# One group's convolution and normalisation split and moved to a later place in the attention of the first two layers

## What was changed

The convolution is made a function. Its first half (the product with the gate `c`, and channels 0 to 127) stays at the end of the projection. The second half (channels 128 to 255) and the gating of both go into the attention phase, behind DVE's copies of the transposed compressed probabilities. Squares, sums, root and reciprocal of this group no longer go with those of groups 2 and 3; they have their own later place on each engine. On PE the group's sums now stand behind the first half of the second weight slot. Its spreading stands between the two `attend` calls, behind a reciprocal that DVE makes after weighting the first branch. DVE scales the group between the second and the third branch, before, ahead of the weighting. The spreading uses PSUM bank 1, before, bank 2.

```diff
+            def convolve(dve, order, ch):
+                z, y = convT[:, 4:6, :], oT[:, 0:2, :]
+                cw = prm(f"conv{l}")
+                if ch == 0:
+                    order(dve.tensor_tensor(z, z, convT[:, 0:2, :], ALU.mult))
+                tap = [cw[:, 3 * ch + j:3 * ch + j + 1] for j in range(3)]
+                order(dve.tensor_scalar(y[:, ch, :], z[:, ch, :], tap[2], None, ALU.mult))
+                for j in (1, 0):
+                    dl = 2 - j
+                    order(dve.scalar_tensor_tensor(y[:, ch, dl:], z[:, ch, :SEQ - dl], tap[j], y[:, ch, dl:],
+                                                   ALU.mult, ALU.add))
+            def gate_convolved(dve):
+                y = oT[:, 0:2, :]
+                return dve.tensor_tensor(y, y, convT[:, 2:4, :], ALU.mult)
...
-                (both halves of the convolution, and the gating, as above)
+                convolve(dve, order, 0)                       # end of the projection, DVE
...
# nsa_out_phase, PE
-                for i in range(3):
+                for i in range(2):
                     mm = sums(i, 2, 2 * i, i == 0)
                 mm.then_inc(*gsum.one())
...
                 turn_cmp(0, 0)
-                pe.wait_ge(*on.at(4))
-                spread_group(2, 2, 0, True)
                 turned_taken(pe, 0)
                 turn_cmp(1, 3)
...
                 rows_half(pe, slots[1], 0, y_banks, fresh=False)
+                sums(2, 1, 0, True).then_inc(*gsum.one())
                 turned_taken(pe, 3)
                 pe.wait_ge(*ready["gate"])
                 attend(0, 0)
-                pe.wait_ge(*on.at(6))
+                pe.wait_ge(*grc.at(2))
+                spread_group(2, 1, 0, True)
+                pe.wait_ge(*on.at(4))
                 attend(1, 2)
                 pe.wait_ge(*fin.at(1))
...
# ACT
-                for i in range(3):
+                for i in range(2):
                     act.wait_ge(*mixed[groups[i]])
                     squares(i)
                 act.wait_ge(*gsum.at(1))
-                act.activation(gr[:, 0:6], PS[:, 2, 0:6], ACT.Sqrt, ...)
+                act.activation(gr[:, 0:4], PS[:, 2, 0:4], ACT.Sqrt, ...)
...
                 split_hi(act, slots[2])
+                act.wait_ge(*mixed[0])
+                squares(2)
+                act.wait_ge(*gsum.at(2))
+                act.activation(gr[:, 4:6], PS[:, 1, 0:2], ACT.Sqrt, ...)
                 act.wait_ge(*nt.at(1))
                 squares(3)
...
# DVE
-                dve.reciprocal(gr[:, 0:6], gr[:, 0:6]).then_inc(*grc.one())
+                dve.reciprocal(gr[:, 0:4], gr[:, 0:4]).then_inc(*grc.one())
...
-                normed(2, 2, 0)
+                convolve(dve, order, 1)
+                gate_convolved(dve).then_inc(*convolved.one())
                 for what, n, q, kk in todo:
                     if what == "mod":
                         mod_sums(dve, order, n, q, kk)
...
                     if br == 0:
                         order(dve.tensor_tensor(O8, src, bc(wgt[:, 0, :], HD), ALU.mult))
+                        dve.wait_ge(*grt.at(2))
+                        dve.reciprocal(gr[:, 4:6], gr[:, 4:6]).then_inc(*grc.one())
                     else:
                         order(dve.tensor_tensor(t8, src, bc(wgt[:, br, :], HD), ALU.mult))
                         ins = dve.tensor_tensor(O8, O8, t8, ALU.add)
                         if br == 1:
                             order(ins)
+                            normed(2, 1, 0)
                         else:
                             ins.then_inc(*fin.one())
```

More of the change, by code:

```diff
@@ L1109, in mix_layer @@
             CONV = {8: 0, 9: 4, 10: 2}
+            def convolve(dve, order, ch):
[12 more added lines that the diff above has]
+                return dve.tensor_tensor(y, y, convT[:, 2:4, :], ALU.mult)
             def proj(blk):
                 nsa_pe, nsa_act, blocks, rotation = nsa_inputs(l, kvcT, QK, VN)
-                pe, act, dve, pool = short_mixers(l, convT, lqT, lkT, lrT, LV, LG, MU, MV, oT, blocks, rotation)
+                pe, act, dve, pool = short_mixers(l, convT, lqT, lkT, lrT, LV, LG, MU, MV, oT, blocks, rotation, convolve)
                 gemm_phase(blk, ("proj", l), token_major, evac, banks=3, split_weights=True,
                            beside=(side_by_side(pe, nsa_pe), side_by_side(act, nsa_act), dve, pool))
-            return proj, lambda blk: nsa_out_phase(blk, l, VN, oT), oT[:, 2:4, :]
+            return proj, lambda blk: nsa_out_phase(blk, l, VN, oT, convolve, gate_convolved), oT[:, 2:4, :]
         def side_by_side(*works):
@@ L1251, in nsa_inputs, with short_mixers @@
             return pe_beside, act_beside, blocks, rotation
-        def short_mixers(l, convT, lqT, lkT, lrT, LV, LG, MU, MV, oT, blocks, rotation):
+        def short_mixers(l, convT, lqT, lkT, lrT, LV, LG, MU, MV, oT, blocks, rotation, convolve):
             S = 8192
@@ L1274, in short_mixers @@
             gw = prm(f"ws{l}").rearrange("p (g t) -> p g t", g=4)
-            cw = prm(f"conv{l}")
             dq = 32 ** -0.5
@@ L1288, in short_mixers @@
             done = sig("short_mixed")
-            state["shorts_mixed"] = {"banks": done.at(2), 2: done.at(2), 3: done.at(1), 0: done.at(3)}
+            state["shorts_mixed"] = {"banks": done.at(2), 2: done.at(2), 3: done.at(1)}
             def pool_beside(pool):
@@ L1396, in dve_beside @@
                 dve.wait_ge(*taken.at(11))
[L1397 to L1406, removed]
+                convolve(dve, order, 0)
             def act_beside(act):
@@ L1501, in short_mixers, with nsa_out_phase @@
             return pe_beside, act_beside, dve_beside, pool_beside
-        def nsa_out_phase(blk, l, VN, oT):
+        def nsa_out_phase(blk, l, VN, oT, convolve, gate_convolved):
             slots, todo = slots_of(("mixed", l))
@@ L1522, in nsa_out_phase @@
             mixed = state.pop("shorts_mixed")
+            convolved = sig("convolved")
+            mixed[0] = convolved.at(1)
             cs, sd, ex, pc, pct, pcs, oc = (sig(n) for n in (
@@ L1662, in _ @@
                 rows_half(pe, slots[2], 0, y_banks, fresh=False)
-                pe.wait_ge(*grc.at(2))
+                pe.wait_ge(*grc.at(3))
                 spread_group(3, 2, 0, True)
@@ L1689, in _ @@
                 act.wait_ge(*gsum.at(1))
-                act.activation(gr[:, 0:6], PS[:, 2, 0:6], ACT.Sqrt, bias=cst("eps"), scale=1.0 / 256).then_inc(*grt.one())
+                act.activation(gr[:, 0:4], PS[:, 2, 0:4], ACT.Sqrt, bias=cst("eps"), scale=1.0 / 256).then_inc(*grt.one())
                 exponentials(0, 1)
@@ L1703, in _ @@
                 split_hi(act, slots[2])
+                act.wait_ge(*mixed[0])
+                squares(2)
+                act.wait_ge(*gsum.at(2))
+                act.activation(gr[:, 4:6], PS[:, 1, 0:2], ACT.Sqrt, bias=cst("eps"), scale=1.0 / 256).then_inc(*grt.one())
                 act.wait_ge(*nt.at(1))
@@ L1707, in _ @@
                     split_hi(act, n)
-                act.wait_ge(*gsum.at(2))
+                act.wait_ge(*gsum.at(3))
                 act.activation(gr[:, 6:8], PS[:, 0, 0:2], ACT.Sqrt, bias=cst("eps"), scale=1.0 / 256).then_inc(*grt.one())
@@ L1829, in _ @@
                     split_lo(dve, n)
-                dve.wait_ge(*grt.at(2))
+                dve.wait_ge(*grt.at(3))
                 dve.reciprocal(gr[:, 6:8], gr[:, 6:8]).then_inc(*grc.one())
```

## The program it belongs to

```python
def short_conv_mixer(h_in, b_gate, c_gate, conv_w):
    z = c_gate * h_in
    y = conv(z, conv_w)            # causal, 3 taps, each channel by itself
    return b_gate * y

def mixer_block(h, ...):
    ... = split_cols(h @ w_in, SPLIT_SIZES)
    outs = stack([short_conv_mixer(...), nsa_mixer(...), gla_mixer(...), gmlp_mixer(...)])
    outs = rms_norm(outs, grp_gain)            # over the 256 channels of each group
    return outs.reshape(B, S, D_MODEL) @ w_o
```

## Where the time went without the edit

| | |
|---|---|
| median of 3 runs | 1518.88 us (1517.07 to 1520.52) |
| profiled execution, its time / span | 1518.78 / 1517.1 us |
| mean granted clock of PE, as a share of 2.4 GHz | 0.988 |
| busy: PE / DVE / ACT / POOL | 95% / 71% / 50% / 27% |
| phase of the change, layer 0 | about 130 to 185 us of the span |
| phase of the change, layer 1 | about 474 to 524 us of the span |

### One profiled run, no edit

One profiled execution on the slowest core, in us unless ns is written; L12 is line 12 of the kernel. 1 busy time (PEld: TensorE's weight loads), 2 busy tenths in 40 slices (PEclk: granted clock), 3 DMA queues, 4 the chain that ended last, 5 costly groups with the idle time before them and its releaser, 6 DMA issues.

```text
span 1517.1 us, 24648 instructions
## 1 busy us (share of the span) xinstructions
PE 1437.3 (95%) x10229; PEld 1329.3 (88%) x10229; DVE 1084.3 (71%) x1448; ACT 762.5 (50%) x1097; POOL 406.7 (27%) x391
## 2 busy tenths in 40 slices
PE   2899899999999999999998899999999999999998
PEld 2888799977899799977998888999889998799987
DVE  5887797799557697799776567776477667565544
ACT  3556465534656465434875346444364444454432
POOL 0221320398121030397000321101419421220022
PEclk9999899999999999999999999999999999999999
DMA  9783659799352469798342025777557656455650
GB/s 392 278 321 118 236 232 350 290 350 346 112 209 84 165 267 347 286 350 330 139 168 98 1 87 215 287 288 261 194 191 283 218 218 226 172 198 219 223 207 28
DMA packets 49502, 340.71 MB, mean 225 GB/s; under 512 B 6640, under 2 KB 7024, under 8 KB 9072
## 3 DMA queue, kind: packets, MB, share of 16 engines
q1 hardware_dynamic: 46224, 333.04, 58.8%
q10 hardware_dynamic: 3168, 6.10, 1.1%
HBM read 338.04 MB, written 1.08 MB: 224 GB/s over the span
## 4 chain that ended last, share of the span: by engine, by line
PE 74%; DVE 10%; POOL 9%; issue 3%; ACT 3%; DMA 1%; SPq 0%; POOLq 0%; DVEq 0%; ACTq 0%
PE PS L592 48%; PE PS L908 14%; POOL acts_hi_lo L890 5%; POOL acts_hi_lo L892 4%; DVE ring L469 2%; DVE weights_hi_lo L458 1%; DVE X L1033 1%; PE PS L957 1%; PE PS L564 1%; DVE spare L771 1%; DVE arena L1030 1%; PE PS L2508 1%; DVE arena L1032 1%; ACT spare L736 1%; DMA X<-in_x_dram 1%
## 5 line engine op out<-in xcount | busy, mean ns | idle before, releaser
L458 DVE TENSOR_TENSOR weights_hi_lo<-ring,weights_hi_lo 128x1024 fp32r<-128x1024 f32 x426 | 550.5, 1316 | 279.1 <-ACT weights_hi_lo L449 278.0
L449 ACT ACTIVATE weights_hi_lo<-ring 128x1024 fp32r<-128x1024 f32 x426 | 444.7, 1058 | 476.4 <-PE PS L592 272.0
L592 PE MATMUL PS<-hi,weights_hi_lo 128*128 128x256 f32 x3456 | 546.2, 282 | 9.9 <-ACT hi L730 8.3
L592 PEld LDWEIGHTS PS<-hi,weights_hi_lo 128*128 128x128 f32 x3456 | 467.7, 189 | 13.0 <-issue 11.1
L908 PE MATMUL PS<-weights_hi_lo,acts_hi_lo 128*128 128x512 f32 x1584 | 377.6, 399 | 3.6 <-DVE heads L1730 2.0
L908 PEld LDWEIGHTS PS<-weights_hi_lo,acts_hi_lo 128*128 128x128 f32 x1584 | 298.4, 189 | 77.1 <-issue 2.7
L890 POOL CAST acts_hi_lo<-arena 128x256 fp32r<-128x256 f32 x142 | 134.3, 946 | 783.4 <-PE PS L908 436.0
L592 PE MATMUL PS<-lo,weights_hi_lo 128*128 128x256 f32 x1728 | 339.3, 281 | 0.0
L592 PEld LDWEIGHTS PS<-lo,weights_hi_lo 128*128 128x128 f32 x1728 | 263.0, 189 | 0.2 <-DVE lo L777 0.2
L469 DVE CUSTOM_DVE_ANT_0 ring<-ring,cond 128x1024 f32<-128x1024 f32 x192 | 253.2, 1356 | 9.7 <-DMA ring<-in_stream_dram 8.7
L892 POOL TENSOR_TENSOR acts_hi_lo<-arena,acts_hi_lo 128x256 fp32r<-128x256 f32 x142 | 170.1, 1198 | 11.4
(11 more groups left out here) (369 smaller groups left out, 1130.7 us busy)
## 6 DMA issues: line engine op xcount, KB each, us to landing
ring<-in_stream_dram SPq DMA_DIRECT2D x313, 1024.0 KB, 4.9
gate_row<-gate_rows_dram ACTq DMA_DIRECT2D x8, 512.0 KB, 3.6
constS<-in_const_dram SPq DMA_DIRECT2D x1, 1856.0 KB, 8.9
cond<-in_rows_dram SPq DMA_DIRECT2D x2, 512.0 KB, 5.2
X<-in_x_dram ACTq DMA_DIRECT2D x1, 1024.0 KB, 9.9
smallS<-in_small_dram SPq DMA_DIRECT2D x1, 883.0 KB, 8.0
out_dram<-X SPq DMA_DIRECT2D x2, 256.0 KB, 2.0
out_dram<-X ACTq DMA_DIRECT2D x2, 256.0 KB, 2.0
```

The source lines that it names most:

```text
L449: act.activation(wsp[:, g % 2, 0, at:at + HALF], ring[:, n % RING, at:at + HALF], ACT.Copy).then_inc(*ready.one())
L458: dve.tensor_tensor(wsp[:, g % 2, 1, at:at + HALF], ring[:, n % RING, at:at + HALF], wsp[:, g % 2, 0, at:at + HALF].bitcast(F32), ALU.subt ...
L592: mm = pe.matmul(o, lhs, rhs, start=k + g + j == 0, stop=k == KD - 1 and j == 2, skip_group_check=True)
```

## On the chip

Change in run time: +0.42%.

The changed kernel is slower: 1525.62 us median (6 runs) against 1519.70 us for the kernel before (6 runs), a ratio of 1.0042 (95% interval 1.0027 to 1.0057). In a later comparison the same pair gave 1.0031 (1.0016 to 1.0045). The time lies above the predicted range, which ended at 1524.5 us.

The account below looks back on a forecast made before the run. It took PE to bound the phase early, DVE late in layer 0 and PE late in layer 1. Plus 1.7 us (layer 0) and 0.4 (layer 1) gave plus 2.1: 1521.0 us, 8 in 10 between 1518.0 and 1524.5.

Parts of the forecast that it names:

- the late loss: Layer 0, late: reciprocal (0.2), spreading (1.1) and second attend (some 4.3 us) delay the last branch to near 173 us, not 169.1.
- That the call would come behind the reciprocal, at the low clock: Layer 0, late: PE's second attend follows DVE's reciprocal and PE's spreading, some 4.3 us at a clock low for most of it.
- its strongest way to the slower side: Clock stays 0.50 through layer 0's second attend (5.3 us) and falls again late in layer 1: about 1523.5 us; slower 0.35.
- The return: Layer 0, products behind the last branch: about 3 us instead of 4.84, because PE has worked before them.
- The early part: Layer 0, up to the first weighting: eight group sums leave PE's chain, about 1.4 us; first weighting ends near 166.1 us.
- Layer 0 as a whole: Whole of layer 0: plus 1.7 us, the early gain already counted.
- Layer 1: Layer 1, late: eight sums return on PE's chain and the spreading now stands in it too, plus 0.4 us.
- the prediction's other way to the slower side: Layer 1, late: PE's clock falls again; together with layer 0's call wholly at 0.50, about 1523.5 us; slower 0.35.

## Review

### Why the prediction was wrong, and where

The main cause of the slowdown is the second attend call of layer 0 on TensorE. The change makes it wait for a reciprocal that VectorE can only give after eight weight sums and the weighting of the first branch. By then TensorE has been idle for 5.1 us and its granted clock is 0.50 (1.2 GHz). The call then takes 5.03 us at that clock, and the last branch waits for it: it ends 7.9 us after the first weighting instead of 2.9. Adding this one wait to the kernel before made it slower by 0.23% (0.10 to 0.37). With the call put back ahead of the wait, and all else of the change kept, 0.12% (0.00 to 0.24) of the slowdown was left. The whole change measured 0.42% (0.27 to 0.57) in one comparison and 0.31% (0.16 to 0.45) in another. The last of these intervals meets that of the call put back, so what that gave back rests on the chain, where the last branch ended 3.9 us after the first weighting and not 7.9, more than on the times.

The mechanism was forecast, but two terms of its sum for layer 0 were mis-sized: the late loss was taken too small, and what would come back behind it too large.

- **That the call would come behind the reciprocal, at the low clock: right.**
- **The late loss was sized too small.** The prediction had the last branch end 3.9 us later; from the first weighting on, the delay was 5.0 us (7.94 against 2.90). Most of the gap is the call: the prediction took 4.3 us, on the guess that the clock is low for most of it only. It was 5.03 us in all four profiles in which it stood behind the reciprocal in layer 0, with the clock at 0.50 to its end, and 5.37 us with the wait alone added. The prediction named this as its strongest way to the slower side, and priced it at 5.3 us.
- **The return was sized too large.** The products behind the call were to take about 3 us instead of 4.84, as TensorE would have worked before them. With the change they took 4.06, 3.70 and 3.95 us in three profiles: the clock was still low when they began. So 0.8 to 1.1 us came back against the profile that the prediction rested on, not 1.8. Against a second execution of the unchanged layer 0, where they took 4.02 us, at most 0.3 us came back. The prediction had taken the price of one execution as that of the kernel.
- **The early part depends on the execution.** The prediction set 1.4 us less for the group sums against about 1.2 us more on VectorE, so that the first weighting would end about when it had, 36.2 us after the first scores. With the change it ended 34.2 to 34.5 us after them in three profiles; with the layer unchanged up to there, 36.3, 35.6 and 34.3. So 0 to 2.1 us were won, and in the execution with 34.3 VectorE's convolution, and not the sums, stood last in the early chain. This is no part of the loss.
- **Layer 0 as a whole: predicted plus 1.7 us.** The terms that the prediction names, 3.9 lost and 1.8 returned, make 2.1; it gives no source for the other 0.4. The phase took 57.0 to 57.1 us in three profiles with the change, against 54.9 and 52.1 us in two without: plus 2.1 or plus 4.9. That the first of these lies near 1.7 is luck, since a larger loss met a larger early gain there. With the change in layer 0 alone the kernel measured 0.31% (0.19 to 0.44) slower, which is 2.9 to 6.7 us, so 1.7 was too little.
- **Layer 1: predicted plus 0.4 us.** With the change in layer 1 alone the ratio was 1.0008 (0.9995 to 1.0020), so no cost is shown there. Its attend calls and spreading took 5.87 us instead of 5.32 in three profiles, as forecast. In a fourth they took 8.80 us, as the second call ran at 0.50 there too: the prediction's other way to the slower side, which came in one profile of four.
- **The starting point.** The kernel before measured 1519.70 us beside the changed one, 0.8 us above the time from which the prediction counted.

By the rows at the full clock (2.64 us for the call, 0.50 for the spreading) the same order would have delayed the last branch by about 1.9 us and not 5.0. This is an estimate, and no run shows it.

The moved half of the convolution is a second, smaller term. With the whole convolution back at the end of the projection the kernel was 0.17% (0.04 to 0.30) slower than before, and the first weighting came 1.4 us sooner after the first scores. As times, this and the whole change are not clearly apart. What remains with the call put back, 0.12%, is not settled; its interval reaches zero.

The 5 us by which the first pair of profiles differs outside the two phases were not shown to belong to the change, nor to be free of it. The largest piece, 2.6 us, is a fall of the clock near 84 us, ahead of all changed code. It was in all six profiles of kernels in which layer 0 was changed, also in that with one wait added, and in neither of the two in which layer 0 was as before. It does not give the whole loss by itself: it was as large (the 48 records took 8.69 us) with the call put back, where 0.12% was left. It is not the same in each execution of one kernel either: in two profiles of the changed kernel these records took 8.56 and 7.47 us. Whether it comes by chance or with the program, and whether it adds to the slowdown, stays open.

### What to carry to other kernels

When work is moved to a later place, look at what stands behind its wait in the other engines' program order: here the wait was harmless for the moved group, and the attend call behind it, ready long before, paid for it. TensorE, idle for 5.1 us until then, also ran the call at the lower clock (5.03 us, not 2.64), so price the work that follows such a stretch by rows at that clock, to its end. And a gain read from a stretch with a low clock in a single profile should be checked against a second execution of the same code before it is set against a loss: here the products that were to give back 1.8 us took 4.84 us in one execution of the unchanged layer and 4.02 in another.

### What the runs showed of the hardware

The low clock comes at different places in executions of the same code. The 48 records at 84 us, behind the same idle of 2.95 to 2.97 us on TensorE, took 5.98 us at a granted clock of 1.00 in one profile and 8.56 us at 0.66 in another, and layer 0's unchanged phase took 52.1 and 54.9 us. In two profiles of the changed kernel itself the 48 records took 8.56 and 7.47 us. The Trainium skill says in "TensorE: Matmul & The Clock Gate", in the section "What's actually happening", that the number of slow matmuls at a kernel's start varies from run to run of one kernel. These two profiles agree, here in the middle of a kernel.

The attend call's 24 records took 2.64 to 2.73 us at a granted clock of 1.00 and 5.03 to 5.37 us at 0.50, close to double. In the changed kernel the clock stayed at 0.50 to the call's end, with TensorE busy for 6.24 of 6.30 us in spreading and call, and was 0.63 on average in the transposes and products that followed, from 174.87 to 180.00 us.

The clock also fell without an idle stretch. With the change in layer 1 alone it was 1.00 up to 502.2 us and 0.50 from 502.6 us on, near the end of layer 1's first attend call, while TensorE was busy for 8.92 of the 8.94 us from 499.62 us to the end of the second call.
